# Two attention stages of an encoder: value products with the values stationary, and two-pass scores

**Profiler page.** The page is one execution under the profiler, slowest core; times in us unless marked ns, Lnnn a source line. Parts: engine busy times, 40 slices in busy tenths (PEclk is TensorE's granted clock), DMA queues, the critical chain, the costliest instruction groups (busy, mean ns, idle before and its releaser), DMA issues. The chain is left out here.

```text
span 2465.5 us, 33778 instructions
## 1 busy us (share of the span) xinstructions
PE 2247.1 (91%) x11932; PEld 1733.7 (70%) x11932; DVE 1456.6 (59%) x2051; ACT 1289.1 (52%) x1621; POOL 345.3 (14%) x254
## 2 busy tenths in 40 slices
PE   4998989998949999999996999999885999999997
PEld 3787876766836777777765887888773777777774
DVE  3223123444367888898884223232455988898886
ACT  4323143444235777777764324333524777767774
POOL 1000023000000222112203212221001122112210
PEclk9998989998969999999997999999887999999998
DMA  3211112000178999999982101010028999999994
GB/s 128 82 46 33 50 57 104 11 21 0 60 266 315 376 384 388 393 383 385 383 314 93 60 24 57 23 47 1 26 116 327 361 381 388 387 390 385 386 388 151
DMA packets 139596, 503.78 MB, mean 204 GB/s; under 512 B 14935, under 2 KB 23511, under 8 KB 136196
## 3 DMA queue, kind: packets, MB, share of 16 engines
q1 hardware_dynamic: 132580, 478.44, 50.6%
q0 software_dynamic: 6944, 24.38, 4.4%
HBM read 472.77 MB, written 31.52 MB: 205 GB/s over the span
## 5 line engine op out<-in xcount | busy, mean ns | idle before, releaser
L1814 DVE TENSOR_TENSOR w_lo<-arena,w_hi_more 128x2048 fp32r<-128x2048 f32 x192 | 430.9, 2286 | 118.5 <-ACT w_hi_more L1810 118.5
L1814 DVE TENSOR_TENSOR w_lo<-arena,w_hi 128x2048 fp32r<-128x2048 f32 x192 | 432.9, 2283 | 25.8 <-ACT w_hi L1810 19.6
L1810 ACT ACTIVATE w_hi<-arena 128x2048 fp32r<-128x2048 f32 x192 | 356.5, 1906 | 12.9 <-PE proj_ps L1828 11.2
L1810 ACT ACTIVATE w_hi_more<-arena 128x2048 fp32r<-128x2048 f32 x192 | 355.8, 1903 | 10.7 <-SPq L271 10.7
L603 ACT ACTIVATE arena<-proj_ps 128x512 f32<-128x512 f32 (+5 forms) x84 | 43.2, 514 | 326.3 <-PE proj_ps L589 282.2
L425 PE MATMUL score_ps<-arena 128*128 128x256 f32 (+6 forms) x576 | 165.6, 411 | 30.1 <-DVE arena L605 10.1
L448 PE MATMUL o_ps<-arena 128*128 128x64 f32 (+1 forms) x1360 | 163.6, 264 | 15.5 <-DVE arena L837 7.5
L522 ACT ACTIVATE arena<-pT_ps 128x512 f32<-128x512 f32 (+3 forms) x172 | 90.7, 528 | 158.5 <-PE pT_ps L436 157.9
L448 PEld LDWEIGHTS o_ps<-arena 128*128 128x128 f32 (+1 forms) x1360 | 150.7, 182 | 27.0 <-issue 16.1
L1828 PE MATMUL proj_ps<-w_lo,x_hi 128*96 128x512 f32 x512 | 161.5, 396 | 0.0
L1828 PE MATMUL pT_ps<-w_lo,h_hi 128*96 128x512 f32 x512 | 161.3, 396 | 0.0
(11 more groups left out here) (216 smaller groups left out, 4929.2 us busy)
## 6 DMA issues: line engine op xcount, KB each, us to landing
arena<-w_gate SPq DMA_DIRECT2D x128, 1024.0 KB, 8.3
arena<-w_up SPq DMA_DIRECT2D x128, 1024.0 KB, 8.0
arena<-w_down SPq DMA_DIRECT2D x128, 1024.0 KB, 6.4
aT<-w_a SPq DMA_DIRECT2D x12, 1024.0 KB, 4.7
arena<-w_c SPq DMA_DIRECT2D x12, 1024.0 KB, 4.8
arena<-w_out SPq DMA_DIRECT2D x2, 4096.0 KB, 16.7
residual_rows<-x SPq DMA_DIRECT2D x12, 512.0 KB, 2.7
normed_rows<-arena SPq DMA_DIRECT2D x12, 512.0 KB, 3.6
```

What stands on the lines that cost most here:

```text
L1810: act.activation(self.hi(run, i), self.raw[:, slot], ACT.Copy).then_inc(self.w_hi, 1)
L1814: dve.tensor_tensor(self.lo(run, i), self.raw[:, self.raw_slot(run, i)], self.hi(run, i).bitcast(F32), ALU.subtract).then_inc(self.w_lo, 1)
```

**Old kernel.**

| what | value |
|---|---|
| median of 3 runs | 2464.1 us (2462.11 to 2467.54) |
| the profiled execution's own time | 2467.51 us |
| its span | 2465.5 us |
| mean granted TensorE clock | 0.949 |
| PE busy over the span | 2247.1 us, 91% |
| DVE, ACT busy over the span | 1456.6 us, 1289.1 us |
| attention of B, attention with projections of C | about 388 to 602 us, about 1392 to 1742 us |
| busy time of the scores' matmuls in C, four forms | 23.8 + 15.0 + 14.0 + 10.6 us |
| B: ScalarE's exponential of 512 columns with its read of the sum, copy of 512 | 0.68 + 0.20 us, 0.59 us |
| load of the output weights, 4096 KB | 16.7 us to landing |

**Reference program.**

```python
# mixer B, 12 heads, all keys of the request: s is (heads, queries, keys)
s = (jnp.einsum('bqhd,bkhd->bhqk', qn, k_nope) + jnp.einsum('bqhr,bkr->bhqk', qr, k_rope)) * scale
p = jax.nn.softmax(s, axis=-1)
return jnp.einsum('bhqk,bkhd->bqhd', p, v)

# mixer C, 16 heads of 64, 16 columns of queries against up to 48 columns of keys
s = jnp.einsum('bjqhd,bwjchd->bhjqwc', qr, kr) * scale
s = jnp.where(mask, s + bias[None], NEG_INF)
p = softmax(s)            # over all keys of the window
o = jnp.einsum('bhjqwc,bwjchd->bjqhd', p, vr)
```

**Patch.** Both mixers use a new class, `TurnedAttention`. The value product has the values as the stationary operand (64 columns of one head) and the transposed probabilities as the moving one; head 0 writes PSUM partitions 0 to 63 and head 1 partitions 64 to 127, the products of both heads are issued in turn, and the result is already (head dimension, queries), so the output transpose is gone. VectorE scales the probabilities by the inverse denominator before they are transposed. In C, q is kept as fp32r hi and lo parts and k as a stack for each head (k hi in the head's own 64 partitions, k lo in the other 64); q hi is in both halves. The scores are two fp32r matmuls. The projections leave PSUM by ScalarE (hi) and then VectorE (lo). Three blocks of the next pair are projected beside the last steps and the fourth after them. The output weights of layer 1 are loaded after C's last projection, to another place.

```diff
+            shared.enter_context(nc.sbuf_tensor("below_c_q", [P, NT * D + 2 * DC * TOK + ARENA - DC * D], F32))
+            c_q_hi, c_q_lo, c_k = part("c_q_hi", 2, TOK), part("c_q_lo", 2, TOK), part("c_k", 2, TOK)
...
+        class TurnedAttention:
+            def __init__(self, name, probs, pT, bias):
+                self.name, self.bias = name, bias
+                self.probs, self.pT = probs, pT
+                self.scored = slots(f"{name}_scored")
+                self.negated = slots(f"{name}_negated")
+                self.exped = slots(f"{name}_exped")
+                self.inverted = slots(f"{name}_den_inverted")
+                self.scaled = slots(f"{name}_probs_scaled")
+                self.turned = slots(f"{name}_turned_p")
+                self.pT_in = slots(f"{name}_pT_in")
+                self.summed = slots(f"{name}_summed")
+                self.o_in = slots(f"{name}_o_in")
+            def group(self, units, j):
+                i = j
+                while i and not units[i - 1].last:
+                    i -= 1
+                return range(i, j + 1)
+            def group_of(self, units, j):
+                return sum(u.last for u in units[:j])
+            def pe(self, pe, units, u0, g0, scores, v, beside=None):
+                n = len(units)
+                for j in range(n + 3):
+                    if j < n:
+                        u = units[j]
+                        pe.wait_ge(self.negated if self.bias else self.exped, after(u0 + j - 2))
+                        for i, h in enumerate(u.heads):
+                            passes = scores(u, h)
+                            for k, (q, keys) in enumerate(passes):
+                                last = pe.matmul(score_ps[:u.nq, j % 2, u.cols(i)], q, keys, start=(k == 0), stop=(k == len(passes) - 1))
+                        last.then_inc(self.scored, 1)
+                    elif beside:
+                        beside(j - n)
+                    if 2 <= j <= n + 1:
+                        u, b = units[j - 2], j % 2
+                        pe.wait_ge(self.scaled, after(u0 + j - 2))
+                        pe.wait_ge(self.pT_in, after(u0 + j - 4))
+                        if u.kt < P:
+                            settle(pe)
+                        for i in range(len(u.heads) * len(u.tiles)):
+                            last = pe.transpose(pT_ps[:u.kt, b, i * u.nq:(i + 1) * u.nq],
+                                                self.probs[:u.nq, b, i * u.kt:(i + 1) * u.kt], ident[:u.nq, :u.nq])
+                        last.then_inc(self.turned, 1)
+                    if 3 <= j <= n + 2 and units[j - 3].last:
+                        u, g = units[j - 3], g0 + self.group_of(units, j - 3)
+                        pe.wait_ge(self.pT_in, after(u0 + j - 3))
+                        pe.wait_ge(self.o_in, after(g - 2))
+                        settle(pe)
+                        heads = [(k, i, h) for k in self.group(units, j - 3) for i, h in enumerate(units[k].heads)]
+                        for m, t in enumerate(u.tiles):
+                            for k, i, h in heads:
+                                at = (i * len(u.tiles) + m) * u.nq
+                                last = pe.matmul(o_ps[h * HD:(h + 1) * HD, self.group_of(units, j - 3) % 2, :u.nq],
+                                                 v(u, h, t), self.pT[:u.kt, k % 4, at:at + u.nq],
+                                                 start=(m == 0), stop=(m == len(u.tiles) - 1))
+                        last.then_inc(self.summed, 1)
+            def dve(self, dve, units, u0, g0, bias, out, beside=None):
+                n = len(units)
+                for j in range(n + 4):
+                    if j < n:
+                        u, b = units[j], j % 2
+                        dve.wait_ge(self.scored, after(u0 + j))
+                        if self.bias:
+                            dve.wait_ge(self.turned, after(u0 + j - 2))
+                            settle(dve)
+                            for i, h in enumerate(u.heads):
+                                bb = bias(u, h)
+                                s, o = score_ps[:u.nq, b, u.cols(i)], self.probs[:u.nq, b, u.cols(i)]
+                                if len(bb.shape) == 3:
+                                    s, o = (y.rearrange("p (b c) -> p b c", b=bb.shape[1]) for y in (s, o))
+                                last = dve.tensor_tensor_reduce(o, s, bb, -1.0, HIGH, ALU.add, ALU.min, nmax[:u.nq, j, i:i + 1])
+                            last.then_inc(self.negated, 1)
+                        else:
+                            dve.tensor_reduce(nmax[:u.nq, j, :len(u.heads)],
+                                              score_ps[:u.nq, b, :u.nk * len(u.heads)].rearrange("p (h k) -> p h k", k=u.nk),
+                                              AX.X, ALU.max, negate=True).then_inc(self.negated, 1)
+                    if 1 <= j <= n:
+                        u, b, k = units[j - 1], (j - 1) % 2, len(units[j - 1].heads)
+                        dve.wait_ge(self.exped, after(u0 + j - 1))
+                        dve.reciprocal(rden[:u.nq, j - 1, :k], den[:u.nq, j - 1, :k]).then_inc(self.inverted, 1)
+                        dve.wait_ge(self.inverted, after(u0 + j - 1))
+                        for i in range(k):
+                            p = self.probs[:u.nq, b, u.cols(i)]
+                            last = dve.tensor_scalar(p, p, rden[:u.nq, j - 1, i:i + 1], None, ALU.mult)
+                        last.then_inc(self.scaled, 1)
+                    if 3 <= j <= n + 2 and units[j - 3].last:
+                        u, g = units[j - 3], self.group_of(units, j - 3)
+                        dve.wait_ge(self.summed, after(g0 + g))
+                        o, to = o_ps[:, g % 2, :u.nq], out(u)
+                        dve.tensor_copy(to, o if len(to.shape) == 2 else o.rearrange("p (r c) -> p r c", c=CB)).then_inc(self.o_in, 1)
+                    if beside and j >= n:
+                        beside(j - n)
+            def act(self, act, units, u0, g0, beside=None, middle=None):
+                n = len(units)
+                for j in range(n + 2):
+                    if j >= 2:
+                        u, b = units[j - 2], j % 2
+                        act.wait_ge(self.turned, after(u0 + j - 2))
+                        act.wait_ge(self.summed, after(g0 + (self.group_of(units, j - 6) if j >= 6 else -1)))
+                        w = len(u.heads) * len(u.tiles) * u.nq
+                        act.activation(self.pT[:u.kt, (j - 2) % 4, :w], pT_ps[:u.kt, b, :w], ACT.Copy).then_inc(self.pT_in, 1)
...
-                self.o_sb = c(2, P)
-                self.att = Attention("b", c, bias=False)
+                self.att = TurnedAttention("b", c(2, 512), Carve()(4, 512), bias=False)
                 assert c.at <= 17408
                 self.proj = Project("b")
                 self.lat = Project("b_latent")
...
-                            lambda u, h: self.q[:, h, u.tile * P:(u.tile + 1) * P],
-                            lambda u, h: self.k[:, h, u.tiles[0] * P:(u.tiles[-1] + 1) * P], v, self.o_sb, None if last else beside)
+                            lambda u, h: [(self.q[:, h, u.tile * P:(u.tile + 1) * P], self.k[:, h, u.tiles[0] * P:(u.tiles[-1] + 1) * P])],
+                            v, None if last else beside)
                 if not last:
-                    self.proj.pe(pe, self.blocks(), 4 * i + 4, first=4)
+                    self.proj.pe(pe, self.blocks(), 4 * i + 4, first=3)
             def act(self, act):
                 act.wait_ge(self.turned_kk, 1)
...
-                self.q = c(2, TOK)
-                self.k = c(TOK)
                 self.v = c(2 * NB, 2 * P)
                 self.window = c(2, C_ROWS, WIN)
                 self.bias = c(2, 7, C_ROWS, CB)
+                assert c.at <= SL * FF * 4
+                c = Carve(SL * FF * 4)
                 self.mask = c(7, CB)
-                self.o_sb = c(2, P)
-                self.att = Attention("c", c, bias=True)
+                probs = c(2, 512)
+                self.w1 = Carve(c.at)(DC, 2 * P)
+                self.att = TurnedAttention("c", probs, c(4, 512), bias=True)
                 assert c.at <= C_PARTS_AT
-                self.w1 = Carve(c.at - DC * 2 * P)(DC, 2 * P)
                 self.proj = Project("c")
+                self.halved = slots("c_halved")
                 self.zeroed = sem("c_zeroed")
                 self.units = units_c()
                 self.tiles = 2 * NB
...
                 one = lambda t, at: product3(cols(at, at + 2 * P), lambda c: h(c, t), lambda c: (v_hi[:, c], v_lo[:, c]), DC)
                 return [wide(one(0, 0), one(P, 2 * P)), wide(one(2 * P, 0), one(3 * P, 2 * P)), one(PROMPT, 0), one(PROMPT + P, 0)]
-            def copies(self):
-                out = [split_heads(lambda h, s=s: self.q[:, h, s:s + HALF], self.scale) for s in (0, HALF)]
```

(135 more changed lines are left out.)

**Predicted.** The prediction took TensorE as the bound in both stages. Net gains of 19 us (latent mixer) and 20 us (neighbourhood mixer) sum to 39 us, discounted a little for the open overlap: 2429 us, range 2400 to 2457.

**Effect.** Run time went up by 1.4%.

The changed kernel takes 2496.7 us (median of 6 runs, 2495.4 to 2498.5), the kernel before 2462.5 us beside it: ratio 1.0139, 95% interval 1.0125 to 1.0152. It is 34 us slower where 35 us faster were forecast. The profiled execution took 2492.2 us and that of the kernel before 2467.5 us, so the two traces lie 25 us apart and not 34.

A forecast was written before the change was run, and what follows sets the result against it.

The forecast's parts named there:

- A likely overlap of the two heads' column halves: Latent mixer: both heads' value products likely run at once; net gain 19 us, or 0 if they do not.
- 24 forecast: Latent mixer: 472 value-product records fall from 0.105 to about 0.055 us each, 24 us saved.
- 4 forecast: Latent mixer: dropping the 34 output transposes gives about 4 us more.
- 4 for pipeline fills: Latent mixer: scaling lengthens the chain from exponential to transpose, about 0.7 us in each of six fills, 4 us lost.
- 5 for stalls: Latent mixer: "some stalls" allowed for in reaching the net 19 us; the prediction gave them no size.
- about 1.5 us for a unit of one head: Neighbourhood mixer: bias, exponential, scaling and transposes loop through two buffers, estimated at 1.5 us per one-head unit.
- 3.5 us less than before: Neighbourhood mixer: 3.5 us gained in each of eight pairs, 28 us in all.
- The gains on TensorE: Neighbourhood mixer: scores save about 25 us, values up to 18, output transposes about 8; much of it can't be cashed.
- the 20 us forecast: Neighbourhood mixer: net gain of 20 us, from 28 us gained in the pairs less 8 us of costs.
- 8 us for a longer evacuation of q and k and the later load of the output weights: Neighbourhood mixer: 8 us lost to evacuation by ScalarE then VectorE ahead of each pair and a later weight load.
- The strongest way to the other side: No overlap, scaling makes VectorE limit every neighbourhood-mixer unit, waits lower TensorE's clock: about 2485 us; slower given 0.11.

**Why the prediction was wrong.**

**The main cause.** The change moved the division by the softmax denominator from the output to the probabilities, and in the neighbourhood mixer this scaling sits between the exponential and the transposes, on VectorE. The neighbourhood part cost 48 us (the kernel took 2496.7 us, and 2448.3 us with the latent part alone). It cost in two ways, each shown by a run. (1) It closed a loop: VectorE scales unit j only behind the bias of unit j+1, and with two probability buffers that bias waits for the transposes of unit j-1. With a third buffer, and nothing else changed, the kernel took 2469.2 us in place of 2496.7: 27 us, all work kept. (2) It was held up by GpSimd: with GpSimd's 4.5 us weight splits cut to 8 of 256 columns the kernel took 2460.9 us, 35 us less. With both, 2435.2 us, 61 us less and 26 us faster than before the change. With the scaling left out and GpSimd's work whole it took 2438.8 us, 58 us less, so nearly all of both costs passes through the scaling. Gains are differences from the kernel before, measured beside each run.

**A likely overlap of the two heads' column halves, 19 us net in the latent mixer:** right in kind, too large. With the latent mixer changed alone the kernel took 2448.3 us, 13.4 us less. The value products gave 20 us (24 forecast; a record went from 0.105 to 0.064 us, where 0.055 had been assumed; the trace shows that only inside a run of records, 0.109 us for two), the output transposes 6 us (4 forecast). The costs were mis-sized: 13 us, where 9 were put down (4 for pipeline fills and, by the difference, 5 for stalls). They stand on the score products (6 us), the transposes of the probabilities (5) and the projections (3) around them; why these steps grew is open. The loop does not bind there: the maximum is only read from PSUM and writes no probability buffer, and TensorE's wait for the scaling is 2.8 us over the stage.

**A loop of "about 1.5 us for a unit of one head" in the neighbourhood mixer:** this step failed. It treated bias, exponential, scaling and transposes as a cycle of two units, because there are two buffers, and followed it along one unit only. In VectorE's queue the scaling of one unit stands behind the next unit's bias; that makes it a cycle of one unit. The trace has bias to bias at 2.2 and 2.6 us for units of one head, with TensorE at the low clock there. From score product to score product two of these units took 4.9 us in place of 3.8, and 3.8 again with the third buffer. A pair's scores took 22.9 us from first to last in place of 16.9, where 3.5 us less than before were forecast.

**The holds by GpSimd:** missing from the sum. The trace of before had part of what was needed: GpSimd was busy for 83 us of that stage, and the division that the change replaced read PSUM, while the new scaling reads and writes SBUF. Its undisturbed durations, 348 and 421 ns for 256 and 384 columns, rise by 0.57 ns a column, those of the bias instruction (422 to 557 ns for the same widths) by 1.05 ns: the scaling runs at about double rate, and it is this form that is held. The Trainium skill ("SBUF — State Buffer", section on the two separate sides of SBUF) says that a VectorE instruction in a two-port mode and a GpSimd instruction lock one port pair, each for its whole length, and that the loser "fully blocks". The traces agree, if the double rate is taken as the sign of such a mode: every scaling that started beside a GpSimd tensor instruction ended 0.08, 0.11 or 0.15 us after it (128, 192, 256 columns) and took up to 3.5 us, and with the split issued as eight instructions of 256 columns none took over 1.07 us and the kernel 2477.0 us, 20 us less.

**The gains on TensorE:** real, and over half hidden by the clock. With both costs removed, the neighbourhood stage is 20 us shorter than before the change (389 against 409 us), and the kernel 13 us faster than with the latent part alone (2435.2 against 2448.3 us), of the 20 us forecast; but that kernel leaves out most of GpSimd's split. TensorE's busy time in the stage fell by 44 us there (384 to 340 us, clock 0.92) and by 18 us only in the changed kernel (366 us, clock 0.84), with the same matmuls. The granted clock fell where TensorE stood idle, as the forecast of the slower side had named: after a wait of 4.7 us it stood at 0.50, the low level, and a 384-column score product took 0.67 us in place of 0.44. So of the 63 us between the two stages (452 and 389 us) 37 are waiting and 26 slower matmuls.

**8 us for a longer evacuation of q and k and the later load of the output weights:** right in sign, somewhat large. TensorE's waits for what VectorE copies out of the projections rose from 6.7 to 10.8 us, and the time from the last projection to the first output product of the layer from 32 to 33 us.

**The strongest way to the other side** named the scaling as VectorE's limit and the clock, 2485 us. It had the right place and too little weight, 11 in 100; and it tied it to halves that do not overlap, which they do. GpSimd was not in it.

**What stays open.** The third buffer and the split in smaller instructions, both of which keep all the work, were not run together. The best kernel measured that does all the work is the one with the latent part alone, 2448.3 us.

**What to carry to other kernels.**

When work is moved to an earlier link of a software pipeline, write down each engine's queue in order with the waits of each entry, and follow the loop through the queues and the buffers, not along one unit: an entry that stands behind another's wait inherits it. A buffer more may be all that is missing. And ask of a new VectorE instruction whose operands are all in SBUF what GpSimd does at that time and how long one of its instructions is; the instructions here that had an operand in PSUM were not held up. Price a wait of TensorE above its length: here 37 us of waiting came with 26 us of slower matmuls.

**What the runs showed of the hardware.**

- fp32 products with 64 stationary columns in the two column halves of the array overlap: two start 7 ns apart and the next two 0.109 us later; one head after the other, records of this size start 0.109 us apart.
- A double-rate scaling on VectorE that starts beside a GpSimd tensor instruction does nothing until that ends: it ended 0.08, 0.11, 0.15 or 0.22 us after it for 128, 192, 256 and (in the run with the split in eight) 384 columns, and 0.35 us of work took up to 3.51 us beside a split of 4.5 us. The bias instruction, with one of its inputs in PSUM, and the reciprocal of one or two columns did not wait.
- Cutting a GpSimd instruction of 4.5 us into eight made it 5.6 us, and still brought 20 us.
